# A new program end for an 8-core hybrid encoder kernel, and a residual buffer of its own for the sample tile

## Chip, cores and metric

The kernel runs on 8 cores of one Trainium2 chip, every core the same program on its own data. The metric is the device time in microseconds of the slowest core. Engines are named as in the profile: PE (TensorE matmul), PEld (its weight loads), DVE (VectorE), ACT (ScalarE), POOL (GpSimd), SP (SyncE, which here only issues DMAs).

## The reference, cut to what matters

Two layers run on 4 prompt sequences of 4096 rows and 8 sample streams of 16 rows, model width 1024. Layer A is a gated recurrence; layer B is sliding-window attention with 16 query heads of 64, 2 key/value heads, a sink per head and a SiLU gate. K and V are computed once, from the residual stream after layer A.

```python
def a_layer(x, conv_hist, h0, ...):
    u = rms_norm(x, norm_g) @ w_in
    xb, gate = u[..., :D_RNN], u[..., D_RNN:]
    xc, conv_new = causal_conv(xb, conv_hist, conv_w, conv_b)
    h, h_last = rglru(xc, h0, wa, ba, wx, bx, lam)
    y = (h * jax.nn.silu(gate)) @ w_out
    return x + y, conv_new, h_last
...
            k_new, v_new = shared_kv(x, *kv_p)
...
            q, gate = b_queries(x, b_norm, b_w_in, q_norm)
            o = swa_prompt(q, k, v, sinks)        # sample rows: swa_sample
            x = x + (o * jax.nn.silu(gate)) @ b_w_out
```

Each core takes half a prompt sequence (2048 rows plus what comes before it) and one sample stream of 16 rows.

## The kernel before

Layer A runs in steps `s` of one of 88 (block, channel) pieces, `NSTEP = 103` in all; every engine has its own instruction stream in this order. In its last blocks each step also makes one half (512 columns) of a 128-row tile m of the residual stream x1: PE multiplies HG by WoutA into PW or PG (L602), DVE adds that to the input rows in XR[m % 2] (L1065), SP stores the tile to DRAM as x1d (L409) and loads the next input rows (`load_xr`, L287 to L295). There are `NV` = 18 tiles; tile 17, the last, is the sample tile with `NS` = 16 rows. XR has two buffers, so tile 17 uses XR[1] after tile 15. Since x1d gets all 128 rows of it, POOL first fills that buffer with zeros (L1203), once tile 15's store has landed, and SP loads the 16 rows after that. On POOL's queue the loads of WoutB (`load_woutb`, L1108, converting to bf16) follow in the same steps.

Layer B runs in iterations `i` over the tiles: iteration i projects tile f = i (K, V, queries, gate), attends for tile a = i - 2 in four steps of four heads, and makes the output projection of tile o = i - 3. Iterations 0 to 2 are interleaved with the last steps of layer A (`IT_SP`, `IT_PE`, `IT_ACT`, `IT_DVE`); this is called the passage here. PE starts iteration 3 when all 36 adds into XR are done. Iterations 3 to 20 follow in a plain loop; the last three have no projection, and in iterations 19 and 20 the sample tile's 16 rows are attended and projected with instructions of full size.

An attention step is: PE scores into PS (L469), ACT exp (`expo`, L711), POOL multiply with the mask EAB into PTT (L1143), PE values into PV (L482, L484), DVE denominator, reciprocal, scaling into TMPO and multiplying by the gate SGB into OG (`attn`, L926 to L932). One bank pair PS and one bank PV serve all four steps. The gate is three ACT operations on P1 (L720 to L722) and a DVE multiply by P1 (L940). OG is transposed by DMA (L354) into OGT; PE then multiplies by WoutB into P1 (L502), DVE adds the residual (L936), SP stores (L386).

The semaphores that the diff touches: `s_x1st` (x1 tile stored), `s_xrz` (zeros written), `s_xrl` (XR loaded), `s_x1` (halves added), `s_sgb` (gate ready), `s_og` (OG quarters written), `s_ogt` (OG transposed), `s_wob` (output projection halves), `s_y` (residual halves), `s_i` (gate matmuls of layer A done).

Of the kernel before, what the change touches and what calls it, by code (L numbers as in the profile page):

```python
# [71 lines left out]
def build(seq=SEQ):  # L72
# [187 lines left out]
    def sp():  # L260
# [127 lines left out]
        for s in range(NSTEP):  # L388
            k, c = divmod(s, 8)
            if s < 8 * FULL0 + 8:  # L390
                for q in at(TURN_AT, s):
                    turn_x(q)
            if s == 4:
                load_consts()
            for q in at(XSL_AT, s):
# [4 lines left out]
            if s in JOB_LOAD:  # L400
                load_job(JOB_LOAD.index(s))
            if s == 3 + 3 * NJOB:
                load_xr(0)
                load_xr(1)
            ht = half_tile(s)
            if ht is not None and ht[2] == 1:
                m = 3 * (ht[0] - FULL0) + ht[1]
                e.wait_ge(s_x1, 2 * m + 2)
                e.dma_start(out=x1d[m * 128:(m + 1) * 128, :], in_=XR[m % 2][:, :]).then_inc(s_x1st[m % 2], 16)  # L409
            ht = half_tile(s - 1)  # L410
            if ht is not None and ht[2] == 1:
                m = 3 * (ht[0] - FULL0) + ht[1]
                if m + 2 < NV:
                    load_xr(m + 2)
            if s == PRO_SP:
                prologue()
            if s in IT_SP:
                iteration(IT_SP[s])
        for i in range(3, NV + 3):
# [13 lines left out]
    def pe():  # L433
# [204 lines left out]
        for i in range(3, NV + 3):  # L638
            iteration(i)

    def act():
# [186 lines left out]
        for i in range(3, NV + 3):  # L828
            iteration(i)

    def dve():
# [479 lines left out]
```

## Time and profile before

| | |
|---|---|
| three runs | 771.94, 774.49, 776.37 us; median 774.49 |
| profiled execution | 774.54 us, of which the span of the slowest core (core 1) is 773.5 |
| spans of the other cores | 764.5 to 772.3 us |
| mean granted clock | 0.918 to 0.927 on all cores |
| busy share of the span, core 1 | PE 78%, DVE 78%, ACT 70%, POOL 59%, PEld 39% |

A profile is one execution, and what is shown of it is the slowest core. Times are microseconds from the start of its span. A clock of 1 is 2.4 GHz for TensorE, 0.5 is 1.2 GHz.

### The profile page before, as it was taken

How to read it: one execution, taken by the hardware profiler on the slowest of the kernel's cores; microseconds unless marked ns; L12 is line 12 of the kernel's file. 1: busy time of each engine (PE TensorE's matmuls, PEld its weight loads, DVE VectorE, ACT ScalarE, POOL GpSimd, SP SyncE). 2: the span in 40 equal slices, each digit the busy share in tenths (PEclk: the TensorE clock that was granted, in tenths of full speed). 3: DMA queues.
4: the chain of work that ended last, by engine and by line, in shares of the span. 5: the costliest groups of instructions: out<-in, count | busy, mean ns of one | idle time of the engine just before them, and what ended most of it. 6: DMA issues, size and time to landing. Idle time of an engine off the chain costs nothing.

```text
span 773.5 us, 13220 instructions; the slowest of 8 cores (764.5 to 773.5 us)
## 1 busy us (share of the span) xinstructions
PE 602.3 (78%) x3509; PEld 298.7 (39%) x3509; DVE 602.6 (78%) x1191; ACT 541.7 (70%) x818; POOL 457.0 (59%) x449
## 2 busy tenths in 40 slices
PE   2564556676587799999987797789999989999664
PEld 0231223333244345555544443244444444444321
DVE  3575999999999999999988554278778867888743
ACT  3587969797888878887876545276777677766520
POOL 1233879686878767767665631356555555565461
PEclk9996977879889999999999799899999999999977
DMA  7973746576573607262613356854575556743321
GB/s 147 202 156 108 184 75 180 115 169 126 132 178 73 174 32 215 81 181 82 193 56 111 92 193 117 174 96 111 136 144 108 128 119 137 114 107 92 85 54 44
DMA packets 119617, 97.08 MB, mean 126 GB/s; under 512 B 97920, under 2 KB 99736, under 8 KB 119545
## 3 DMA queue, kind: packets, MB, share of 16 engines
q1 hardware_dynamic: 114361, 86.80, 44.5%
q0 software_dynamic: 5184, 9.44, 8.0%
q8 instruction: 31, 0.51, 0.3%
q14 instruction: 41, 0.34, 0.2%
HBM read 64.28 MB, written 18.19 MB: 107 GB/s over the span
## 4 chain that ended last, share of the span: by engine, by line
issue 23%; ACT 22%; PE 20%; DVE 19%; DMA 7%; POOL 7%; SPq 1%; DVEq 1%; ACTq 0%; POOLq 0%
PE P L495 5%; PE PW L602 4%; DVE TI L1014 4%; DMA XS<-xt 4%; PE P L502 3%; ACT A L804 3%; DVE TI L1035 2%; POOL PTT L1143 2%; ACT TI L774 2%; PE XP L571 2%; ACT XNK L654 2%; DVE SS L950 2%; DVE XNK L860 2%; ACT PE L711 2%; PE PG L585 2%
## 5 line engine op out<-in xcount | busy, mean ns | idle before, releaser
L1143 POOL TENSOR_TENSOR PTT<-PE,EAB 128x1024 bf16<-128x1024 f32 x68 | 147.8, 2182 | 116.6 <-ACT PE L711 107.3
L1014 DVE SCALAR_TENSOR_TENSOR TI<-XP,PVT,TI 128x384 f32<-128x384 f32 (+1 forms) x264 | 152.5, 596 | 23.6 <-ACT TI L774 21.8
L571 PE MATMUL XP<-XNT,WinX 128*128 128x387 bf16 (+1 forms) x704 | 150.3, 365 | 14.6 <-DMA XNT<-XNK 10.5
L711 ACT ACTIVATE PE<-PS,MNEG 128x1024 f32<-128x1024 f32 x68 | 75.3, 1108 | 79.3 <-PE PS L469 77.9
L1035 DVE TENSOR_TENSOR_SCAN TI<-LA,HC,TI 128x384 f32<-128x384 f32 (+1 forms) x88 | 101.2, 1150 | 12.1 <-POOL TI L1184 11.5
L1184 POOL TENSOR_TENSOR TI<-A,TI 128x384 f32<-128x384 f32 (+1 forms) x88 | 96.6, 1097 | 15.0 <-ACT A L804 14.9
L571 PEld LDWEIGHTS XP<-XNT,WinX 128*128 128x128 bf16 x704 | 75.2, 108 | 75.9 <-issue 41.5
L617 PE MATMUL GR<-XCb,WG 128*128 128x384 bf16 (+1 forms) x176 | 46.1, 347 | 72.5 <-POOL XCb L1159 36.6
L1174 POOL TENSOR_TENSOR A<-LA 128x384 f32<-128x384 f32 (+1 forms) x88 | 90.9, 1033 | 0.0
L1159 POOL CAST XCb<-TI 128x384 bf16<-128x384 f32 (+1 forms) x88 | 47.8, 543 | 63.0 <-DVE TI L1014 62.6
L1167 POOL TENSOR_TENSOR HG<-TI,SG 128x384 bf16<-128x384 f32 (+1 forms) x48 | 46.4, 966 | 63.8 <-DVE TI L1035 47.3
L774 ACT ACTIVATE TI<-XP,PVT 128x384 f32<-128x384 f32 (+1 forms) x88 | 58.5, 666 | 33.6 <-PE XP L571 18.5
L602 PE MATMUL PW<-WoutA,HG 128*128 128x512 bf16 (+1 forms) x264 | 65.5, 393 | 19.5 <-POOL HG L1167 12.0
L495 PE MATMUL P<-WinB,XNK 128*128 128x512 bf16 x320 | 78.1, 394 | 2.4 <-DVE X L936 1.1
L502 PE MATMUL P<-WoutB,OGT 128*128 128x512 bf16 x272 | 67.0, 403 | 6.4 <-DMA OGT<-OG 6.2
L585 PE MATMUL PG<-XNT,WinG 128*128 128x384 bf16 (+1 forms) x384 | 70.5, 329 | 0.0
L791 ACT ACTIVATE GR<-GR,BAH 128x384 f32<-128x384 f32 (+1 forms) x88 | 48.6, 552 | 26.9 <-PE GR L617 26.3
L797 ACT ACTIVATE LA<-GR,CH 128x384 f32<-128x384 f32 (+1 forms) x88 | 59.4, 675 | 5.8 <-DVE TI L1035 5.8
L932 DVE TENSOR_TENSOR OG<-TMPO,SGB 128x256 bf16<-128x256 f32 x68 | 56.9, 837 | 2.3
L940 DVE TENSOR_TENSOR SGB<-SGB,P 128x1024 f32<-128x1024 f32 x17 | 20.7, 1220 | 48.0 <-ACT SGB L722 48.0
L617 PEld LDWEIGHTS GR<-XCb,WG 128*128 128x128 bf16 x176 | 15.5, 102 | 98.7 <-issue 90.6
L585 PEld LDWEIGHTS PG<-XNT,WinG 128*128 128x128 bf16 x384 | 38.4, 101 | 25.2 <-issue 3.6
(154 smaller groups left out, 1113.6 us busy)
## 6 DMA issues: line engine op xcount, KB each, us to landing
XS<-xt SPq DMA_DIRECT2D x32, 512.0 KB, 5.3
x1d<-XR SPq DMA_DIRECT2D x18, 512.0 KB, 2.9
XR<-xt SPq DMA_DIRECT2D x17, 512.0 KB, 3.8
BST<-w_in_b SPq DMA_DIRECT2D x16, 512.0 KB, 6.2
XS<-x1d SPq DMA_DIRECT2D x9, 512.0 KB, 4.1
X<-x1d SPq DMA_DIRECT2D x9, 512.0 KB, 4.0
yp<-XS SPq DMA_DIRECT2D x8, 512.0 KB, 3.0
yp<-X SPq DMA_DIRECT2D x8, 512.0 KB, 3.0
```

Source lines behind the costliest of these rows:

```text
L495: ins = e.matmul(P[:, half * 512:(half + 1) * 512], xcol(kc), WinB[:, kc, c0 + half * 512:c0 + (half + 1) * 512], start=(kc == 0), stop=(k ...
L502: ins = e.matmul(P1[:, half * 512:(half + 1) * 512], v3(OGT)[:, kc, :], WoutB[:, kc, half * 512:(half + 1) * 512], start=(kc == 0), stop=( ...
L571: ins = e.matmul(XP[s % NXP][:, 0:n + 3], WinX[:, c, kc, :], XNT[k % 2][:, kc, X0 - 3:X0 + n], start=(kc == 0), stop=(kc == NCH - 1))
L585: ins = e.matmul(PG[j % 2][:, 0:n], WinG[:, cj, kc, :], XNT[kj % 2][:, kc, X0:X0 + n], start=(kc == 0), stop=(kc == NCH - 1))
L602: ins = e.matmul(out_bank(w)[0:n, :], HG[:, (8 * (kt - FULL0) + kc) % NHG, off:off + n], WoutA[:, kc, f * 512:(f + 1) * 512], start=(kc == ...
L711: e.activation(PX[st % 2][:, :], PS[:, :], AF.Exp, bias=MNEG[:, 0:1])._wait_ge(s_sc, g + 1).then_inc(s_exp, 1)
L774: e.activation(TI[:, s % NTI, 0:n], XP[s % NXP][:, 0:n], AF.Identity, bias=PVT[:, 32 + c:33 + c], scale=PVT[:, c:c + 1])._wait_ge(s_x, s + ...
L1014: e.scalar_tensor_tensor(TI[:, s % NTI, 0:n], XP[s % NXP][:, t:t + n], PVT[:, 8 * t + c:8 * t + c + 1], TI[:, s % NTI, 0:n], ALU.mult, ALU ...
L1035: ins = e.tensor_tensor_scan(t[:, 0:n], l[:, 0:n], t[:, 0:n], HC[:, cj:cj + 1], ALU.mult, ALU.add)
L1143: e.tensor_tensor(PTT[st % 2][:, :], PX[st % 2][:, :], EAB[:, st].rearrange("p r a j q -> p (r a j q)"), ALU.mult)._wait_ge(s_exp, g + 1). ...
L1174: e.tensor_tensor(A2[:, j % NA2, 0:n], LA[:, j % NLA, 0:n], LA[:, j % NLA, 0:n], ALU.mult)._wait_ge(s_ea, j + 1).then_inc(s_a2, 1)
L1184: e.tensor_tensor(TI[:, j % NTI, 0:n], A2[:, j % NA2, 0:n], TI[:, j % NTI, 0:n], ALU.mult)._wait_ge(s_ti, j + 1).then_inc(s_b, 1)
```

## The change

There are two parts.

In the passage, the sample tile gets a residual buffer of its own, XRS, placed over the region of XCb. POOL fills it with zeros at step 91, after the last gate matmul (`s_i`); SP loads the 16 rows at step 92. The wait for tile 15's store (`s_x1st`) moves from POOL to SP, ahead of the store of tile 17.

At the end, iterations 18, 19 and 20 are replaced by a written-out sequence for tile A = 16 and the sample tile S = 17. Even steps of A use PS and PV, odd ones P0 and PM. S makes its scores for all heads in one bank pair with 64 columns per matmul, one exp of 512 columns per partition, four POOL multiplies of 128 columns, and four DVE steps on 16 rows; it has its own OGS and OGTS (over XNK) and its output projection goes to P0. The order on every engine is new. POOL keeps iteration 18 and then does S. In full, for DVE:

```diff
@@ (declarations)
+    OGS, OGTS = XNK[0], XNK[1]
+    sb("PADT", [128, NCH * PITCH // 2 - D // 2])
+    XRS = sb("XRS", [128, D])
@@ sp
             if m == NV - 1:
-                e.wait_ge(s_xrz, 1)
-                e.dma_start(out=XR[m % 2][:NS, :], in_=xs[:, :]).then_inc(s_xrl[m % 2], 16)
                 return
...
+                if m == NV - 1:
+                    e.wait_ge(s_x1st[m % 2], 16 * (m // 2))
+                e.dma_start(out=x1d[m * 128:(m + 1) * 128, :], in_=xr_of(m)[:, :]).then_inc(s_x1st[m % 2], 16)
...
+            if s == 92:
+                e.wait_ge(s_xrz, 1)
+                e.dma_start(out=XRS[:NS, :], in_=xs[:, :]).then_inc(s_xrs, 16)
...
+        A, S = NV - 2, NV - 1
+        turn_og(A - 1)
+        ... (K2 and QNT transposes of S, stores of its K and V)
+        turn_og(A)
+        store_y(A - 1)
+        e.wait_ge(s_og, 4 * S)
+        e.wait_ge(s_kv, A)
+        e.wait_ge(s_gbb, A - 1)
+        e.dma_start_transpose(out=v3(OGTS)[:, :, 0:NS], in_=OGS[0:NS, :]).then_inc(s_ogts, 16)
+        store_y(A)
+        store_y(S)
@@ pe
-        for i in range(3, NV + 3):
+        for i in range(3, NV):
             iteration(i)
+        scores(0)
+        e.wait_ge(s_qn, S)
+        e.wait_ge(s_qsq, S)
+        scores(1)
+        scores(2)
+        values(0)
+        scores(3)
+        values(1)
+        e.wait_ge(s_ogt, 16 * (A - 1))
+        e.wait_ge(s_sgb, S)
+        out_proj(P1, OGT, 128, 0)
+        out_proj(P1, OGT, 128, 1)
+        values(2)
+        ... (scores of S: 8 matmuls of 64 columns into PS)
+        values(3)
+        ... (values of S, four groups, into P0, P0, PV, PM)
+        e.wait_ge(s_ogt, 16 * A)
+        out_proj(P1, OGT, 128, 0)
+        out_proj(P1, OGT, 128, 1)
+        e.wait_ge(s_ogts, 16)
+        out_proj(P0, OGTS, NS, 0)
+        out_proj(P0, OGTS, NS, 1)
@@ act
+        expo(0)
+        expo(1)
+        ... (gate of S: Exp)
+        expo(2)
+        ... (gate of S: Ln, Exp)
+        expo(3)
+        e.wait_ge(s_pt, 4 * (A - 1) + 3)
+        ... (exp of S, 2 x 256 columns per partition)
@@ dve
+        e.wait_ge(s_sgb, A)
+        e.wait_ge(s_ogt, 16 * (A - 1))
+        attn(PV, SGB[A % 3], OG, 128, 4 * (A - 1), 0)
+        attn(PM, SGB[A % 3], OG, 128, 4 * (A - 1) + 1, 1)
+        e.tensor_tensor(SGB[S % 3][:, :], SGB[S % 3][:, :], P1[:, :], ALU.mult)._wait_ge(s_sig, S).then_inc(s_sgb, 1)
+        attn(PV, SGB[A % 3], OG, 128, 4 * (A - 1) + 2, 2)
+        resid(A - 1, P1, 128, 0)
+        resid(A - 1, P1, 128, 1)
+        attn(PM, SGB[A % 3], OG, 128, 4 * (A - 1) + 3, 3)
+        e.wait_ge(s_sgb, S)
+        e.wait_ge(s_x1t[S % 3], 16 * (S // 3))
+        attn(P0, SGB[S % 3], OGS, NS, 4 * (S - 1), 0)
+        attn(P0[:, 512:D], SGB[S % 3], OGS, NS, 4 * (S - 1) + 1, 1)
+        attn(PV, SGB[S % 3], OGS, NS, 4 * (S - 1) + 2, 2)
+        attn(PM, SGB[S % 3], OGS, NS, 4 * (S - 1) + 3, 3)
+        resid(A, P1, 128, 0)
+        resid(A, P1, 128, 1)
+        resid(S, P0, NS, 0)
+        resid(S, P0, NS, 1)
@@ pool
-            ht = half_tile(s)
-            if ht is not None and 3 * (ht[0] - FULL0) + ht[1] == NV - 3 and ht[2] == 1:
-                e.wait_ge(s_x1st[(NV - 1) % 2], 16 * ((NV - 1) // 2))
-                e.memset(XR[(NV - 1) % 2][:, :], 0.0).then_inc(s_xrz, 1)
+            if s == 91:
+                e.wait_ge(s_i, NG)
+                e.memset(XRS[:, :], 0.0).then_inc(s_xrz, 1)
...
+        e.wait_ge(s_pvm, 4 * (NV - 3) + 3)
+        e.wait_ge(s_exp, 4 * (NV - 2) + 1)
+        for par in range(2):
+            for blk in range(2):
+                c0 = par * 256 + blk * 128
+                ins = e.tensor_tensor(PTT[0][:, c0:c0 + 128].rearrange("p (s j q) -> p s j q", s=4, j=2),
+                                      PX[0][:, c0:c0 + 128].rearrange("p (s j q) -> p s j q", s=4, j=2),
+                                      EAB[:, :, par, blk, :, 0:NS], ALU.mult)
+        ins.then_inc(s_pt, 1)
```

`attn` in the new end is the DVE part of an attention step as before, with the bank, the gate, the target and the number of rows n as arguments; its last operation, OG from TMPO and SGB, signals `s_og`.

## Rows read from the trace of the kernel before

**Rows 1.** Chain of waits, passage: start us, length us, what.

```profile
483.98 2.94 DMA x1d<-XR
487.03 0.96 POOL XR L1203
488.06 4.14 DMA XR<-xs
...
493.58 0.66 issue
...
494.85 6.12 PE P L495 x16
```

**Rows 2.** Timeline, passage: start us, us, engine, line, operation, tiles, [idle before <-releaser].

```profile
472.42 0.52 SPq L409 DMA_DIRECT2D x1d<-XR  x1
...
478.26 0.33 SPq L295 DMA_DIRECT2D XR<-xt  x1
...
483.35 1.23 DVE L976 TENSOR_TENSOR QN<-P,R 128x1024 bf16<-128x1024 f32 x1 [2.50 <-DMA QNT<-QN]
...
486.12 1.89 PE L602 MATMUL PW<-WoutA,HG 128*16 128x512 bf16 x8 [0.50 <-DVE XR L1065]
...
487.84 1.89 PE L602 MATMUL PG<-WoutA,HG 128*16 128x512 bf16 x8
...
498.13 1.06 ACT L722 ACTIVATE SGB<-SGB 128x1024 f32<-128x1024 f32 x1
...
501.34 1.11 ACT L711 ACTIVATE PE<-PS,MNEG 128x1024 f32<-128x1024 f32 x1 [2.15 <-PE PS L469]
```

**Rows 3.** Timeline, POOL and SP around step 91 and 92.

```profile
454.45 0.80 POOL L1167 TENSOR_TENSOR HG<-TI,SG 128x288 bf16<-128x288 f32 x1 [4.12 <-DVE TI L1037]
...
455.79 1.25 SPq L357 DMA_TRANSPOSE K2C<-KD  x1
```

**Rows 4.** Windows: busy us of PE, PEld, DVE, ACT, POOL, then PEclk, DMA share, GB/s.

```profile
492.00:494.00 2.00, 0.00 (x0) 0.00 (x0) 1.27 (x2) 0.00 (x0) 0.49 (x1) 0.80 1.11 301
```

**Rows 5.** Timeline of core 6, PE at the start of iteration 3.

```profile
486.01 0.40 PE L469 MATMUL PS<-QNT,K 64*128 64x256 bf16 x4 [3.12 <-DVE XR L1065]
486.33 3.63 PE L495 MATMUL P<-WinB,XNK 128*128 128x512 bf16 x16
```

**Rows 6.** DMA queues: packets, MB, share of 16 engines over the span.

```profile
q0 software_dynamic: 5184, 9.44, 8.0%
```

**Rows 7.** Timeline, end of the loop and iteration 18, core 1.

```profile
713.21 2.13 POOL L1143 TENSOR_TENSOR PTT<-PE,EAB 128x1024 bf16<-128x1024 f32 x1 [2.69 <-ACT PE L711]
713.23 2.39 DVE L932 TENSOR_TENSOR OG<-TMPO,SGB 128x256 bf16<-128x256 f32 x1
...
729.11 1.11 ACT L711 ACTIVATE PE<-PS,MNEG 128x1024 f32<-128x1024 f32 x1 [4.14 <-PE PS L469]
...
730.30 2.28 POOL L1143 TENSOR_TENSOR PTT<-PE,EAB 128x1024 bf16<-128x1024 f32 x1 [2.84 <-ACT PE L711]
...
730.73 1.22 SPq L354 DMA_TRANSPOSE OGT<-OG  x1
...
733.44 1.22 DVE L940 TENSOR_TENSOR SGB<-SGB,P 128x1024 f32<-128x1024 f32 x1 [2.84 <-ACT SGB L722]
...
735.10 5.51 PE L502 MATMUL P<-WoutB,OGT 128*128 128x512 bf16 x16
...
745.29 0.16 DVE L926 TENSOR_TENSOR SMO<-PV,SINKE 128x4 f32<-128x4 f32 x1 [0.48 <-PE PV L484]
...
746.16 0.42 DVE L932 TENSOR_TENSOR OG<-TMPO,SGB 128x256 bf16<-128x256 f32 x1
```

**Rows 8.** Chain of waits, the last of it.

```profile
761.32 3.09 DMA OGT<-OG
...
764.65 6.09 PE P L502 x16
770.76 0.69 DVE X L936
```

More of the change, by code:

```diff
@@ L240, in kvslots, with xr_of @@
                 VA[:, v % NAH], VAC if v == NV - 1 else VA[:, (v - 1) % NAH])
+    def xr_of(m):
+        return XRS if m == NV - 1 else XR[m % 2]
     def out_bank(w):
@@ L637, in pe, with scores @@
         e.wait_ge(s_sg, GF)
-        for i in range(3, NV + 3):
+        for i in range(3, NV):
             iteration(i)
+        A, S = NV - 2, NV - 1
+        K2c, K2p, VAc, VAp = kvslots(A)
+        K2s, K2sp, VAs, VAsp = kvslots(S)
+        def scores(st):
+            kvh = st // 2
+            P = PS if st % 2 == 0 else P0
+            if st >= 2:
+                e.wait_ge(s_exp, 4 * (A - 1) + st - 1)
+            elif st == 0:
+                e.wait_ge(s_exp, 4 * (A - 1))
+            for blk, Kt in ((0, K2p), (1, K2c)):
+                for par in range(2):
+                    c0 = par * 512 + blk * 256
+                    ins = e.matmul(P[:, c0:c0 + 256], Kt[64 * par:64 * par + 64, kvh, :],
+                                   v3(QNT[A % 3])[64 * par:64 * par + 64, 2 * st:2 * st + 2, :], start=True, stop=True)
+            ins.then_inc(s_sc, 1)
@@ new lines, in values @@
+        def values(st):
+            kvh = st // 2
+            g = 4 * (A - 1) + st
+            P = PV if st % 2 == 0 else PM
+            e.wait_ge(s_pt, g + 1)
+            if st == 0:
+                e.wait_ge(s_va, A + 1)
+                e.wait_ge(s_den, 3 * g)
+            elif st == 1:
+                e.wait_ge(s_kn, NV)
+                e.wait_ge(s_va, NV)
+                e.wait_ge(s_vout, 2)
+                e.wait_ge(s_sqk, NV)
+            else:
+                e.wait_ge(s_den, 3 * (g - 1))
+            for jj in range(4):
+                c0 = (jj % 2) * 512 + (jj // 2) * 128
+                e.matmul(P[:, jj * 65:(jj + 1) * 65], PTT[st % 2][:, c0:c0 + 128], VAp[:, kvh, :],
+                         start=True, stop=False)
+                ins = e.matmul(P[:, jj * 65:(jj + 1) * 65], PTT[st % 2][:, c0 + 256:c0 + 384],
+                               VAc[:, kvh, :], start=False, stop=True)
+            ins.then_inc(s_pvm, 1)
@@ new lines, in out_proj @@
+        def out_proj(P, T, n, half):
+            for kc in range(NCH):
+                ins = e.matmul(P[0:n, half * 512:(half + 1) * 512], v3(T)[:, kc, 0:n],
+                               WoutB[:, kc, half * 512:(half + 1) * 512], start=(kc == 0), stop=(kc == NCH - 1))
+            ins.then_inc(s_wob, 1)
+        e.wait_ge(s_qnt[A % 3], 16 * ((A + 2) // 3 if A % 3 else A // 3))
+        e.wait_ge(s_k2t[A % NAH], 16 * (A // NAH + 1))
+        scores(0)
+        e.wait_ge(s_qn, S)
+        e.wait_ge(s_qsq, S)
@@ new lines, in pe @@
+        scores(1)
[8 more added lines that the diff above has]
+        values(2)
+        e.wait_ge(s_qnt[S % 3], 16 * ((S + 2) // 3 if S % 3 else S // 3))
+        e.wait_ge(s_k2t[S % NAH], 16 * (S // NAH + 1))
+        e.wait_ge(s_k2c, 16)
+        e.wait_ge(s_exp, 4 * (A - 1) + 3)
+        for kvh in range(2):
+            for blk, Kt in ((0, K2sp), (1, K2s)):
+                for par in range(2):
+                    c0 = par * 512 + blk * 128 + kvh * 64
+                    ins = e.matmul(PS[:, c0:c0 + 64], Kt[64 * par:64 * par + 64, kvh, :],
+                                   v3(QNT[S % 3])[64 * par:64 * par + 64, 4 * kvh:4 * kvh + 4, 0:NS], start=True, stop=True)
```

85 lines of the change are left out of this document (75 added, 10 removed).

## The prediction, made before the changed kernel had run

> **What bounds the kernel now.** I read the clocks of all cores first (no die stands apart), then the chain that ended last in order of time, then the timeline in the two places that the diff touches: the passage from the recurrent layer to the attention layer (about 445 to 512 us) and the end (from 728 us). No engine is full in either; both are chains of single waits. In the passage the chain goes: store of tile 15 to x1d, POOL's memset of XR1, load of the sample rows into it, the last add, and only then TensorE's next iteration. The reader should see three pieces in a row, 2.94, 0.96 and 4.14 us, in which nothing computes, and after them the 16 matmuls of the query projection taking 6.12 us [rows 1], where another core needs 3.63 [rows 5]. Between the places run 15 iterations of 15.7 us on average, from 494.24 [rows 1] to 729.11 [rows 7], whose chain is circular (no step waits for a fixed time), so a shift in the passage should reach the end. At the end the chain is: transpose of the last OG, 16 matmuls at low clock, one add, store [rows 8].
>
> The sum is made against the profiled execution: span 773.5 us, time 774.54, so 1.04 lies outside the span. The median of the three runs is 774.49, so no correction is needed.
>
> **The passage.** *Buffer.* XRS needs neither tile 15's store nor tile 17's turn in XR1. The memset moves to POOL's step 91; its wait for all gate matmuls costs nothing, since the multiply before it already needs ScalarE's work after them. POOL idles 4.12 us before its operation at 454.45 [rows 3], and the 0.96 us memset [rows 1] ends there. If that cover were gone, it would cost 0.96. SP's new wait and load come just ahead of K2C's transpose at 455.79 [rows 3]; behind the wait are that transpose and the loads of X1 3 to 5 and of XR. The wait is over before SP gets there; the extra issue delays them some 0.4 us, and their readers come several us later: nothing.
>
> With the rows ready, the two adds of tile 17 wait for TensorE alone. Its two groups of eight run 486.12 to 489.73 [rows 2]; the add then takes 0.7, and the restart 0.66 after it [rows 1], so iteration 3 begins at 491.1 and not at 494.24: 3.1 gained.
>
> *What is given back.* POOL's memset stood ahead of the WoutB loads in POOL's queue. Without it the third and fourth load go out at about 473.3 and 475.2, right after the adds that they wait for, not after 487. There the store of tile 14 (issued 472.42) is under way, and SP is stuck on its landing until 478.26; behind it are the XR load and the transposes of K and QNT, and VectorE's QN waits 2.50 us for that QNT until 483.35 [rows 2]. The adds, then TensorE's last groups, come after QN. The software queue took 8.0% of 16 engines over 773.5 us for 36 equal loads [rows 6]: 1.7 us of all engines each. One of the two, interleaved with the store, delays it by about 1.8; the other falls mostly into a gap behind. Bounds: 0 (they fill holes) and 3.6 (both count). I take 1.8, as the second is issued when the store is half done.
>
> The Trainium skill, "DMA: Bandwidth & Descriptors", section "Issuing engines are not separate DMA queues", says that transfers from different issuers run on the same 16 engines and interleave; were POOL's queue separate, the term would be 0 and the total 1.8 better. No row before shows these two loads beside that store.
>
> *The clock.* TensorE idles from 489.7; the granted clock averages 0.80 in 492 to 494 [rows 4], so it falls in there, and the projection runs mostly at the 1.2 GHz level. Core 6 restarts after 3.12 us of idleness and stays full: 3.63 for the 16 [rows 5]. With the load gone the gap is 1.4 us, so I take full clock: 2.5 less on TensorE. Of it 2.1 is on the path, because ScalarE, whose exp at 501.34 waits for the next scores, is busy until 499.19 with the gate [rows 2]. Bounds 0 and 2.5 (the wait for QNT may open a gap of about 2 us before the last groups). Passage: 3.1 - 1.8 + 2.1 = 3.4 gained; bounds -0.5 and 5.6.
>
> **The end.** The loop stops after iteration 17; A is tile 16, S the 16-row sample tile, o=15 the tile before A. Removed for S: four exps of 1.11 and four POOL multiplies of 2.13, replaced by one half-size exp and four multiplies of 128 columns; S gets its own OG and P0. Moved: ScalarE runs A's first two exps before S's gate; DVE's gate multiply (SGB) comes after two attention steps. I walk it in the clock of the profile, from A's first exp at 729.11 [rows 7], which nothing new delays (its scores follow the same projection).
>
> ScalarE: exp 0 to 730.22, exp 1 to 731.35, gate Exp to 732.4; exp 2 needs POOL's first multiply, which ends at 732.58 [rows 7], so to 733.8; gate Ln and Exp to 736.05; exp 3 to 737.2.
> POOL: 730.30, then back to back from 732.6 and 734.8 to 736.9, the fourth from 737.2 to 739.4.
> DVE: o=15's OGT, issued at 730.73 [rows 7], lands after 3.1 [rows 8] at 733.85, which frees OG. One attention step is 1.3 us (745.29 to 746.58), its last operation, OG from TMPO and SGB, 0.42 of it. But at 713.23 that operation took 2.39, ending 0.28 after the POOL multiply of 713.21 to 715.34 [rows 7]. So it waits for a running multiply. Step 0's comes due at 734.9, within the third multiply: done 737.3. Step 1's comes due at 738.2, within the fourth: done 739.8. Gate multiply 1.22: 741.1, where it ended at 734.66 before, and P1 is free for o=15's output projection only now: 741.2, not 735.10 [rows 7].
>
> The rule for this is in the Trainium skill, "SBUF — State Buffer", section "Who interferes with whom": a DVE operation with two SBUF inputs waits for a GpSimd one that reads SBUF, for its whole length. By that rule, the row agrees; were there no lock, the gate multiply would end at 738.0 and the sum be about 3 better.
>
> From 741.2: 16 matmuls, TensorE nearly idle before, between 5.51 [rows 7] and 6.09 [rows 8], take 5.9: 747.1. Values 2: 747.6. Attention 2: 749.0. Two residual adds of 0.7 (they stand ahead of step 3 in DVE's queue): 750.4. Attention 3: 751.7, so A's OG is complete 5.1 later than the 746.58 of before [rows 7]. Meanwhile for S: scores 748.2; exp, between 0.56 (half of 1.11) and 1.11, take 0.65: 748.9; four multiplies of 128 columns, between 0.27 each (an eighth of 2.13) and 0.80 (the 128x288 row [rows 3]), take 0.5 each, nearer to the share: 751.0; values from 751.2, the first group ready before DVE is free. Four attention steps on 16 rows at the same 1.3 each: 756.9. Transpose 3.1 plus issue: 760.1. A's projection starts at 755.1 under this and ends between 758.8 and 761.3. S's projection from about 760.8 takes 3.63 at full clock (TensorE has worked five us by then) or 6.09; take 3.7: 764.5. Last add: 765.3. Before, the last add ends at 771.45 and the span 2.05 later [rows 8]: 767.3. The end gains 6.2. Bounds: 12.5 (no collision, all projections at 3.63: last add 759) and 2.5 (POOL's four at 0.8, S's projection at 6.09).
>
> If SP's order bit: the store of tile 15 and S's K and Q transposes stand before the OG transposes, but each is released earlier than what follows it. The output stores of A and S come after both: nothing.
>
> Sum: 774.5 - 3.4 - 6.2 = 764.9.
>
> **Rivals.**
> *End without collisions.* The OG operations slip between POOL's multiplies (0.2 us decides at 734.8) and the clock holds: end 12.5 gained, passage 3.4: 758.6. For it: a tenth of a us decides whether step 0's OG or the third multiply starts first. Against: step 1's still meets the fourth. Chance 0.17.
> *Passage gives nothing.* Both loads delay the store, the gap before the last groups drops the clock: +0.5, with 6.2 from the end: 768.8. Chance 0.18.
> *End gives little.* 2.5 with the passage's 3.4: 768.6. Chance 0.12.
> *The forward loads choke SP.* One mechanism: in a full DMA queue a transfer takes far longer. The store of tile 14 took 5.8 us against the 2.94 of tile 15's [rows 1, 2]. If it and the XR load and the transposes behind it each took another 2.9, with four in series, 11.6 would come against 3.1 and 6.2: 776.8 with the clock's 2.1 lost to the gap, slower. It decides from 9.3 us of delay on. Against: the loads are 3.4 us of DMA work in total, then they are over. Chance 0.03.
> *The change moves nothing*, as the end is paced by TensorE's low clock anyway and the passage's gain is eaten by QNT: within 2 us. Chance 0.03.
> The forecast itself: 0.47.
>
> **Numbers.** The likeliest case is 764.9, its own spread 762 to 768. The range of 759 to 769.5 takes in most of the three next cases and leaves out about 0.15. A measurement of this kernel tells about 0.5% (3.9 us) from no change. Faster by more than that: the forecast and the first three rivals, less a little at their slow edges, 0.92; within: 0.05; slower: 0.03.
>
> **What would show it.** In the profile after: POOL's memset before 454 and no wait for XRS; iteration 3's first scores 1 to 3 us earlier with the matmuls after them at 3.6; two WoutB loads near 474 and tile 16's XR load issued later than 5.8 after tile 14's store. In the end: OG operations of over 1 us twice before the gate multiply; o=15's projection 12 us after A's first exp and at low clock; A's OG complete about 22.6 after that exp, the last add 36 after. I am wrong if the gate multiply ends within 9 us of it, if the QNT landing moves by over 4, or if iterations 3 to 17 change their pace.

## The result, and the profile after

| | before | after |
|---|---|---|
| median of six runs | 774.89 us (771.94 to 813.44) | 768.43 us (761.03 to 797.13) |
| ratio, undisturbed runs | 1 | 0.9891, 95% interval 0.9848 to 0.9933 |
| profiled execution: time, span of the slowest core | 774.54, 773.5 (core 1) | 769.66, 768.3 (core 3) |
| spans of the other cores | 764.5 to 772.3 | 752.9 to 768.3 |
| span of a core, mean over eight cores and the undisturbed runs | 769.0 (16 runs, taken with experiments 1 to 4) | 758.2 (4 runs, standard error 1.0) |

The changed kernel is faster by about 8.4 us (0.0109 times 774.49; by the interval 5.2 to 11.8), where 9.6 were predicted. In two of its six runs (776.45 and 797.13 us) some cores were disturbed by a lower clock; such runs are left out of every ratio and mean span here, and the profile of experiment 3 is of such a run. The last line is used below, because the metric, as a maximum over eight cores, hides gains of 1 or 2 us in its own scatter. Its two figures were not taken together, and the one for the kernel before came out at 766.6, 768.4 and 768.7 when it was taken with other experiments, so their difference, 10.8, is less certain than the error of 1.0 says.

To compare the eight cores I read five lengths from each core's timeline, all defined by instructions that both kernels have: *restart*, from the issue of the first WoutB load to the first scores of iteration 3; *QN wait*, VectorE's idle time ahead of the last QN before them; *loop*, from those scores to tile A's first exp; *gate*, from that exp to the end of the gate multiply; *tail*, from that exp to the end of the last residual add. Means over eight cores of the profiled execution, core 1 in brackets:

| us | restart | PE idle before | QN wait | 16 projection matmuls | loop | gate | tail |
|---|---|---|---|---|---|---|---|
| before | 24.4 (25.5) | 3.7 (4.5) | 2.0 (2.5) | 5.4 (6.2) | 234.3 (234.9) | 5.6 (5.6) | 43.9 (42.3) |
| after | 24.7 (23.9) | 1.4 (1.4) | 4.2 (4.1) | 3.6 (3.6) | 234.5 (231.5) | 12.2 (11.5) | 35.3 (34.6) |

**The passage.** The timeline of core 1, the core of [rows 1] and [rows 2] (start us, length us, engine, line, operation, tiles, idle before and releaser):

```profile
442.42 0.95 POOL L1401 MEMSET XRS<- 128x1024 f32 x1
...
447.93 0.38 SPq L423 DMA_DIRECT2D XRS<-xs  x1
...
464.56 0.83 SPq L415 DMA_DIRECT2D x1d<-XR  x1
...
465.70 0.53 POOL L1307 DMA_DIRECT2D WoutB<-w_out_b  x1 [3.65 <-DVE XR L1224]
...
467.80 0.53 POOL L1307 DMA_DIRECT2D WoutB<-w_out_b  x1 [1.56 <-DVE XR L1224]
...
469.28 0.33 SPq L299 DMA_DIRECT2D XR<-xt  x1
...
477.07 1.23 DVE L1132 TENSOR_TENSOR QN<-P,R 128x1024 bf16<-128x1024 f32 x1 [4.07 <-DMA QNT<-QN]
...
484.83 0.40 PE L508 MATMUL PS<-QNT,K 64*128 64x256 bf16 x4 [1.39 <-DVE XRS L1224]
485.16 3.63 PE L534 MATMUL P<-WinB,XNK 128*128 128x512 bf16 x16
...
489.47 1.10 ACT L846 ACTIVATE PE<-PS,MNEG 128x1024 f32<-128x1024 f32 x1
```

The memset stands 42 us ahead of the restart, nothing waits for XRS, TensorE restarts 1.39 us after its last work and its 16 matmuls take 3.63 us instead of the 6.12 of [rows 1]. The two WoutB loads go out beside the store of tile 14, and QN's wait for QNT is 4.07 us instead of the 2.50 of [rows 2]. The last row is the second exp of iteration 3, 4.64 us after the first scores; before, it came 7.10 after them (501.34 in [rows 2], the scores at 494.24).

**The end.** The same core, from tile A's first exp; it answers to [rows 7]:

```profile
716.29 1.11 ACT L973 ACTIVATE PE<-PS,MNEG 128x1024 f32<-128x1024 f32 x1 [4.04 <-PE PS L694]
...
721.34 0.16 DVE L1270 TENSOR_TENSOR SMO<-PV,SINKE 128x4 f32<-128x4 f32 x1 [3.45 <-DMA OGT<-OG]
...
721.92 2.12 POOL L1342 TENSOR_TENSOR PTT<-PE,EAB 128x1024 bf16<-128x1024 f32 x1
...
722.21 2.12 DVE L1276 TENSOR_TENSOR OG<-TMPO,SGB 128x256 bf16<-128x256 f32 x1
...
724.28 2.12 POOL L1342 TENSOR_TENSOR PTT<-PE,EAB 128x1024 bf16<-128x1024 f32 x1 [0.24 <-ACT PE L973]
...
725.23 1.46 DVE L1276 TENSOR_TENSOR OG<-TMPO,SGB 128x256 bf16<-128x256 f32 x1
...
726.61 1.21 DVE L1287 TENSOR_TENSOR SGB<-SGB,P 128x1024 f32<-128x1024 f32 x1
...
727.96 5.25 PE L723 MATMUL P<-WoutB,OGT 128*128 128x512 bf16 x16 [4.75 <-DVE SGB L1287]
...
736.82 0.42 DVE L1276 TENSOR_TENSOR OG<-TMPO,SGB 128x256 bf16<-128x256 f32 x1
...
750.21 0.68 DVE L1280 TENSOR_TENSOR X<-X,P 16x512 f32<-16x512 f32 x1 [1.05 <-PE P L723]
```

Both OG operations collide with a POOL multiply: the first ends 0.29 us after the multiply of 721.92, the second 0.29 after that of 724.28. The gate multiply ends at 727.82, 11.5 after the exp, and the output projection of tile 15 starts at 727.96, 11.7 after it. Three cores end the gate multiply so, 11.5 after the exp, and five 12.6 after it: on one of these, core 3, the transposed OG lands 7 us after the exp instead of 5, step 0's OG (739.26 below) meets the fourth multiply, and step 1's is free. On those five the last OG of tile 15, in the loop, had met a multiply too (2.3 us) and held up its own transpose.

The chain of waits that ended last, on core 3 (start us, length us, what); it answers to [rows 8]:

```profile
739.26 2.23 DVE OG L1276
...
744.08 4.91 PE P L723 x16
...
753.16 3.06 DMA OGT<-OG
...
756.47 9.10 PE P L723 x32
```

The stretched OG is on it, and the projections of tile A and the sample tile run as one row of 32 matmuls behind tile A's transpose.

**The loop on the slowest core.** Cores 2 and 3 ended last although their passage and end are like the others'. The windows of two cores over the same 120 us (busy us of PE, PEld, DVE, ACT, POOL; PEclk, DMA share, GB/s):

```profile
core 1: us, PE busy (x) PEld busy (x) DVE busy (x) ACT busy (x) POOL busy (x), PEclk, DMA share, GB/s
...
520.00:640.00 120.00, 112.99 (x805) 54.36 (x806) 94.91 (x200) 85.27 (x110) 68.25 (x32) 1.00 0.57 124
...
core 3: us, PE busy (x) PEld busy (x) DVE busy (x) ACT busy (x) POOL busy (x), PEclk, DMA share, GB/s
...
520.00:640.00 120.00, 120.00 (x744) 55.23 (x743) 79.45 (x178) 81.96 (x102) 61.75 (x29) 0.81 0.50 117
```

On core 3 TensorE is never idle, its granted clock is 0.81, and it completes fewer instructions (744 against 805). Its loop takes 243.9 us and core 2's 242.7; the mean of the six others is 231.6. Without these 12 us the slowest core would be core 7 with 763.4.

### The profile page after: what moved, and what is told of

Read it like the earlier page. It is cut to its first block, busy times and chain, and to the rows that moved or that the text cites. A ratio compares the mean times of both kernels' runs of the same rounds, so it can differ in the third digit from the quotient of the medians.

```text
span 768.3 us, 13190 instructions; the slowest of 8 cores (752.9 to 768.3 us)
## 1 busy us (share of the span) xinstructions
PE 611.1 (80%) x3501; PEld 300.2 (39%) x3501; DVE 595.8 (78%) x1191; ACT 539.0 (70%) x815; POOL 449.3 (58%) x449
## 4 chain that ended last, share of the span: by engine, by line
PE 34%; ACT 20%; DVE 17%; issue 16%; DMA 6%; POOL 5%; SPq 2%; DVEq 1%; ACTq 0%; POOLq 0%
PE P L534 11%; PE P L541 6%; PE PW L641 4%; DVE TI L1170 4%; DMA XS<-xt 3%; ACT A L939 3%; DVE TI L1191 2%; ACT XNK L789 2%; ACT LA L932 2%; ACT TI L909 2%; PE XP L610 2%; PE PS L508 2%; ACT L939 2%; PE PG L624 2%; PE P L723 2%
## 5 line engine op out<-in xcount | busy, mean ns | idle before, releaser
L1342 POOL TENSOR_TENSOR PTT<-PE,EAB 128x1024 bf16<-128x1024 f32 x64 | 137.4, 2152 | 117.2 <-ACT PE L846 114.5
L846 ACT ACTIVATE PE<-PS,MNEG 128x1024 f32<-128x1024 f32 x60 | 66.6, 1109 | 67.8 <-PE PS L508 66.2
L1191 DVE TENSOR_TENSOR_SCAN TI<-LA,HC,TI 128x384 f32<-128x384 f32 (+1 forms) x88 | 97.6, 1109 | 12.2 <-POOL TI L1383 11.5
L534 PE MATMUL P<-WinB,XNK 128*128 128x512 bf16 x320 | 84.7, 419 | 1.1 <-DVE XS L1092 0.5
L1366 POOL TENSOR_TENSOR HG<-TI,SG 128x384 bf16<-128x384 f32 (+1 forms) x48 | 46.4, 966 | 62.0 <-DVE TI L1191 47.4
L624 PE MATMUL PG<-XNT,WinG 128*128 128x384 bf16 (+1 forms) x384 | 67.8, 319 | 0.0
L541 PE MATMUL P<-WoutB,OGT 128*128 128x512 bf16 x224 | 57.5, 416 | 1.3 <-DMA OGT<-OG 1.3
L534 PEld LDWEIGHTS P<-WinB,XNK 128*128 128x128 bf16 x320 | 31.1, 104 | 43.3 <-issue 31.7
L1088 DVE TENSOR_TENSOR OG<-TMPO,SGB 128x256 bf16<-128x256 f32 x60 | 46.4, 773 | 2.1
```

The source lines that it names most:

```text
L534: ins = e.matmul(P[:, half * 512:(half + 1) * 512], xcol(kc), WinB[:, kc, c0 + half * 512:c0 + (half + 1) * 512], start=(kc == 0), stop=(k ...
L541: ins = e.matmul(P1[:, half * 512:(half + 1) * 512], v3(OGT)[:, kc, :], WoutB[:, kc, half * 512:(half + 1) * 512], start=(kc == 0), stop=( ...
L624: ins = e.matmul(PG[j % 2][:, 0:n], WinG[:, cj, kc, :], XNT[kj % 2][:, kc, X0:X0 + n], start=(kc == 0), stop=(kc == NCH - 1))
L1191: ins = e.tensor_tensor_scan(t[:, 0:n], l[:, 0:n], t[:, 0:n], HC[:, cj:cj + 1], ALU.mult, ALU.add)
L1342: e.tensor_tensor(PTT[st % 2][:, :], PX[st % 2][:, :], EAB[:, st].rearrange("p r a j q -> p (r a j q)"), ALU.mult)._wait_ge(s_exp, g + 1). ...
```

## The experiments

All ratios are against the kernel before, on the same chip; "cores" is the change of the mean core span against the same runs of before (standard error of each mean 0.3 to 0.8; the difference of the two means is given).

| | ratio, 95% interval | cores | restart | QN wait | loop | gate | tail |
|---|---|---|---|---|---|---|---|
| 1 end only | 0.9914, 0.9882 to 0.9945 | -7.4 | 25.5 | 2.3 | 236.2 | 12.1 | 35.7 |
| 2 passage only | 0.9982, 0.9957 to 1.0008 | -2.4 | 25.1 | 4.7 | 232.7 | 5.6 | 43.9 |
| 3 loads late | 0.9850, 0.9824 to 0.9876 | -11.7 | 22.3 | 1.7 | 233.4 | 11.5 | 35.1 |
| 4 gate multiply first | 0.9887, 0.9859 to 0.9916 | -11.2 | 24.5 | 4.0 | 234.5 | 10.7 | 34.6 |
| 5 scaling in PSUM, end | 0.9851, 0.9801 to 0.9901 | -11.2 | 24.0 | 3.9 | 232.9 | 10.8 | 34.0 |
| 6 scaling in PSUM, all | 0.9748, 0.9709 to 0.9786 | -18.2 | 23.7 | 3.7 | 227.6 | 9.1 | 33.1 |
| 7 end reordered | 0.9847, 0.9807 to 0.9887 | -13.1 | 24.6 | 4.2 | 232.0 | 10.2 | 31.7 |
| 8 = 7 and 3 | 0.9813, 0.9775 to 0.9852 | -14.8 | 22.6 | 2.4 | 233.2 | 10.2 | 31.9 |
| 9 = 6, 7 and 3 | 0.9732, 0.9696 to 0.9767 | -20.5 | 22.6 | 2.6 | 228.7 | 7.9 | 30.8 |
| 10 = 9, values ahead | 0.9715, 0.9692 to 0.9737 | -23.1 | 22.4 | 1.8 | 229.7 | 7.9 | 27.5 |

### 1 and 2: each part alone

```diff
 # 1: the new end with the passage of before
+            if ht is not None and 3 * (ht[0] - FULL0) + ht[1] == NV - 3 and ht[2] == 1:
+                e.wait_ge(s_x1st[(NV - 1) % 2], 16 * ((NV - 1) // 2))
+                e.memset(XR[(NV - 1) % 2][:, :], 0.0).then_inc(s_xrz, 1)
 # 2: the kernel before with XRS
+            if s == 91:
+                e.wait_ge(s_i, NG)
+                e.memset(XRS[:, :], 0.0).then_inc(s_xrz, 1)
```

> The new end alone; the passage as before the change. My theory (the end carries the gain, the passage's start gives nothing): from tile A's first exp to the last add 35 us on the average of the cores, as in the changed kernel, against 44 before; ratio 0.987 to 0.992. From the first WoutB load to the first scores of iteration 3 24.4 us as before, and the projection behind them again 5 to 6.4 us on most cores. Rival (the passage carries half or more): ratio 0.995 or more.

> The new buffer for the sample rows alone; the end as before. My theory: the two WoutB loads that go out early cost what the missing memset and load give, so the first scores of iteration 3 come 24 to 25.5 us after the first WoutB load, as before, but the matmuls after them take 3.63, worth about 2 us: ratio 0.996 to 0.999. Rival A (my prediction's sizes, 1.8 lost of 3.1): 22.7 us and ratio 0.995. Rival B (nothing at all): ratio 1.000.

The end alone measured 0.9914 (6.7 us), the passage alone 0.9982 (1.4 us, its interval 3.3 faster to 0.6 slower). In mean core spans they are 7.4 and 2.4 us, together 9.8, against 10.8 (error at least 1.0) for both at once: as far as this can tell, the parts add. The passage alone fits my theory (restart 25.1, ratio in 0.996 to 0.999); its interval excludes rival A's 0.995 and not rival B's 1.000, so in the metric the gain of the passage is not shown, only in the mean core spans. The end alone restarted 1 us later than the 24.4 expected, which was not followed. In the end-only run the old chain is there again, on core 1:

```profile
485.91 0.95 POOL L1396 MEMSET XR<- 128x1024 f32 x1 [18.42 <-DMA x1d<-XR]
...
490.29 0.68 DVE L1218 TENSOR_TENSOR XR<-XR,PW 16x512 f32<-16x512 f32 x1 [6.52 <-DMA XR<-xs]
...
492.24 0.61 PE L505 MATMUL PS<-QNT,K 64*128 64x256 bf16 x4 [5.64 <-DVE XR L1218]
```

In the passage-only run core 1 shows the worst case of what the early loads cost:

```profile
470.95 0.53 POOL L1119 DMA_DIRECT2D WoutB<-w_out_b  x1 [3.84 <-DVE XR L1076]
...
472.68 0.53 POOL L1119 DMA_DIRECT2D WoutB<-w_out_b  x1 [1.20 <-DVE XR L1076]
...
479.18 0.33 SPq L298 DMA_DIRECT2D XR<-xt  x1
480.85 1.23 SPq L377 DMA_TRANSPOSE QNT<-QN  x1
...
485.46 1.23 DVE L984 TENSOR_TENSOR QN<-P,R 128x1024 bf16<-128x1024 f32 x1 [7.59 <-DMA QNT<-QN]
```

QN waits 7.59 us there, the restart comes 29.7 us after the first load instead of 25.5 before, and core 1 is the slowest of that execution.

### 3: the third and fourth WoutB load held back

The only edit against the changed kernel is a wait on POOL for tile 15's store, so that these loads go out where they did before, without the memset:

```diff
+                    if s == NG + K_SCAN + 1:
+                        e.wait_ge(s_x1st[(NV - 1) % 2], 16 * ((NV - 1) // 2))
                     e.wait_ge(s_x1, 30 + s - NG - K_SCAN)
```

> The changed kernel with one wait more: POOL holds the third WoutB load, and so all behind it, until tile 15's x1 store has landed, as the memset's wait did before. If the early loads delay tile 14's store and the QNT transpose: QN waits 2.5 us or less for QNT, the first scores of iteration 3 come 21.5 to 22.5 us after the first WoutB load on the average of the cores (24.7 in the changed kernel), and the time falls by 2 to 3 us against it, ratio to before about 0.986. Rival (QNT is late for another reason): 24 to 25 us, no gain.

Core 1:

```profile
467.00 0.56 SPq L415 DMA_DIRECT2D x1d<-XR  x1
...
471.97 0.33 SPq L299 DMA_DIRECT2D XR<-xt  x1
...
477.45 1.23 DVE L1132 TENSOR_TENSOR QN<-P,R 128x1024 bf16<-128x1024 f32 x1 [2.17 <-DMA QNT<-QN]
...
481.97 3.17 POOL L1307 DMA_DIRECT2D WoutB<-w_out_b  x6 [17.48 <-DMA x1d<-XR]
```

QN's wait falls from 4.2 to 1.7 us (means) and the restart comes 2.5 us sooner; cores 4 to 7 alone give a restart of 22.0 and a wait of 1.7. This is what the early loads give back, shown by the one edit that moves them. In time it is smaller than the 2 to 3 us expected: mean core span 0.8 us less than the changed kernel's with an error of 1.1, and experiment 8 against 7, the same edit again, 1.8 with an error of 0.8. The ratios of each pair overlap.

### 4 and 5: the collisions

Experiment 4 moves the gate multiply one place up, between the two attention steps. Experiment 5 leaves the order and lets the OG operation read PSUM: the scaling writes PV in place instead of TMPO (TensorE then waits for `s_og` where it waited for `s_den`).

```diff
 # 4
         attn(PV, SGB[A % 3], OG, 128, 4 * (A - 1), 0)
+        e.tensor_tensor(SGB[S % 3][:, :], SGB[S % 3][:, :], P1[:, :], ALU.mult)...
         attn(PM, SGB[A % 3], OG, 128, 4 * (A - 1) + 1, 1)
-        e.tensor_tensor(SGB[S % 3][:, :], SGB[S % 3][:, :], P1[:, :], ALU.mult)...
 # 5
-            e.tensor_tensor(T_[0:n, :].rearrange("p (j d) -> p j d", j=4), O3[:, :, 0:64],
+            e.tensor_tensor(O3[:, :, 0:64], O3[:, :, 0:64],
...
-            e.tensor_tensor(OGx[0:n, st * 256:(st + 1) * 256], T_[0:n, :], G[0:n, st * 256:(st + 1) * 256],
+            e.tensor_tensor(OGx[0:n, ...].rearrange("p (j d) -> p j d", j=4), O3[:, :, 0:64],
+                            G[0:n, ...].rearrange("p (j d) -> p j d", j=4),
```

> The changed kernel with the gate multiply of the sample tile moved ahead of attention step 1 on VectorE. If the two OG operations that wait for POOL's multiplies set the start of tile 15's output projection: it starts 2 to 2.5 us earlier after tile A's first exp (12.4 in the changed kernel's average), and the last add comes 33 us after that exp instead of 35.3; time 2 us less. Rival: the start is set by ScalarE's gate chain or TensorE, so it moves by less than 1 us, or what is won there is lost at attention step 1, which now comes 1.2 later: last add at 35.

> The changed kernel with the attention output scaled in place in PSUM in the new end, so that the OG operation has one input from PSUM and one from SBUF; TensorE waits for OG where it waited for the scaling. Lock theory (the operation waits for POOL's multiply because both its inputs are in SBUF): every OG operation of the end takes 0.45 us or less, also beside a multiply; the gate multiply ends about 9 us after tile A's first exp and not 12.2, the output projection of tile 15 starts by 9.5, and the last add comes about 32.5 us after the exp instead of 35.3. Rival (the operation waits for something else of POOL's or for a semaphore): OG operations of 1.5 to 2.2 us remain and the gate multiply ends at 11.5 to 12.6.

Core 1 of experiment 4, then of experiment 5:

```profile
731.31 2.21 DVE L1276 TENSOR_TENSOR OG<-TMPO,SGB 128x256 bf16<-128x256 f32 x1
...
733.45 1.21 DVE L1286 TENSOR_TENSOR SGB<-SGB,P 128x1024 f32<-128x1024 f32 x1
```

```profile
725.06 8.66 POOL L1342 TENSOR_TENSOR PTT<-PE,EAB 128x1024 bf16<-128x1024 f32 x4 [2.62 <-ACT PE L973]
...
731.81 0.42 DVE L1275 TENSOR_TENSOR OG<-PV,SGB 128x256 bf16<-128x256 f32 x1
...
733.15 0.42 DVE L1275 TENSOR_TENSOR OG<-PM,SGB 128x256 bf16<-128x256 f32 x1
```

In experiment 4 step 0's OG still collides, and the gate multiply stands behind it: it ends 11.3 us after the exp on six cores, and 9.2 on the two (4 and 6) where the transposed OG landed 2 us sooner and step 0 met the third multiply instead of the fourth. So tile 15's projection starts 1.5 us sooner (mean, 11.0 after the exp instead of 12.4) and not 2 to 2.5; it takes 5.8 us there instead of 5.3, tile A's OG is complete 1.0 sooner, and the tail gains 0.7. Theory and rival each had a part of this. In experiment 5 POOL multiplies from 725.06 to 733.72 without a break, and both OG operations run in the middle of it in 0.42 us; the gate multiply ends 10.8 after the exp on every core, 1.4 earlier, and the tail falls with it (35.3 to 34.0). The 9 and 32.5 expected were not reached, because tile 15's last OG, which the loop still makes the old way, met a multiply on all eight cores (2.3 us) and its transpose landed 7 us after the exp; in experiment 6, where it takes 0.42, the gate multiply ends at 9.1. That the operations fell to 0.42 beside a running multiply settles that POOL's multiply stretched the operation, and that it did so through the second input in SBUF. The Trainium skill, "SBUF — State Buffer", section "Who interferes with whom", says that a VectorE instruction with at most one SBUF input does not contend with GpSimd; these two rows agree.

### 6: the same edit in the loop too

```diff
-                    e.wait_ge(s_va, a + 1)
-                e.wait_ge(s_den, 3 * g)
+                    e.wait_ge(s_va, a + 1)
+                e.wait_ge(s_og, g)
 # and the two operations of attn in the loop as in experiment 5
```

> The same in the loop as well, for all 64 attention steps. Lock theory: no OG operation over 0.5 us anywhere, VectorE's busy time falls by some 20 us, the end is as in the run before. In the loop the chain passes one of these waits in some iterations, so 0 to 8 us less over the 15 iterations. Rival: TensorE's values now wait for OG and not for the scaling, 0.45 us later in each of 64 steps, and the loop grows by up to 10 us.

Groups of VectorE by form (busy us, mean ns of one, then idle us), of the changed kernel and of experiment 6:

```profile
L1088 DVE TENSOR_TENSOR OG<-TMPO,SGB 128x256 bf16<-128x256 f32 x60 | 46.4, 773 | 2.1
L1276 DVE TENSOR_TENSOR OG<-TMPO,SGB 128x256 bf16<-128x256 f32 x4 | 3.5, 875 | 0.1
L1276 DVE TENSOR_TENSOR XNK<-TMPO,SGB 16x256 bf16<-16x256 f32 x4 | 1.6, 412 | 0.1
```

```profile
L1087 DVE TENSOR_TENSOR OG<-PV,SGB 128x256 bf16<-128x256 f32 x60 | 25.4, 424 | 2.1
L1084 DVE TENSOR_TENSOR PV<-PV,SMO 128x256 f32<-128x256 f32 x60 | 25.9, 432 | 2.1
```

The 60 operations of the loop take 25.4 us instead of 46.4 (1.4 per iteration less), and the scaling costs in PSUM 8 ns more than to SBUF (432 against 424). Of 21 us on VectorE about 5 reach the path: the loop takes 227.6 against 232.9 in experiment 5. In mean core spans this edit of the loop is worth 7.0 us, about as much as the whole new end (7.4), and the change under study had nothing to do with it.

### 7 to 10: the end in another order

Experiment 7 takes the gate multiply between the two attention steps as in experiment 4, lets TensorE issue all of tile A's values and the sample tile's scores before tile 15's output projection, puts that tile's residual adds behind three of the sample tile's steps, and gives tile A's transposed OG a buffer of its own. 8 adds experiment 3's wait, 9 also experiment 6's PSUM operand.

```diff
 # 7, TensorE
-        e.wait_ge(s_ogt, 16 * (A - 1))
-        e.wait_ge(s_sgb, S)
-        out_proj(P1, OGT, 128, 0)
-        out_proj(P1, OGT, 128, 1)
         values(2)
         ... (scores of S)
         values(3)
+        e.wait_ge(s_ogt, 16 * (A - 1))
+        e.wait_ge(s_sgb, S)
+        out_proj(P1, OGT, 128, 0)
+        out_proj(P1, OGT, 128, 1)
 # 10, TensorE: the values of S in four groups t, against 9
         for t, P in ((0, P0[:, 0:512]), (1, P0[:, 512:D]), (2, PV), (3, PM)):
+            if t == 3:
+                (wait for s_ogt and s_sgb, out_proj of tile 15: moved here)
```

> The changed kernel with the gate multiply after attention step 0, TensorE making values 2, the sample scores and values 3 ahead of tile 15's output projection, tile A's OG transposed into a buffer of its own (XNK2), and the residual adds of tile 15 after the sample tile's step 2. If the end is set by everything being queued behind that projection: tile A's OG is complete about 14.5 us after its first exp and not 22, the sample tile's about 21, and the last add comes 28 to 30 us after the exp, 5 to 7 less than 35.3; time 755 to 761 on undisturbed cores. Rival (three output projections at low clock set the end): the last add at 33 or later, since TensorE idles just as long before each.

> The reordered end and the WoutB loads held back together. If the two are independent: first scores 22.3 us after the first WoutB load, last add 28 to 30 us after tile A's first exp, ratio to before 0.976 to 0.980. Rival (a gain in the passage is given back in the loop): ratio as the reordered end alone.

> The changed kernel with the scaling in PSUM in loop and end, the reordered end and the WoutB loads held back. If the three gains lie in different stretches they add: first scores of iteration 3 at 22.4 us after the first WoutB load, loop 227.6 us, last add 30 us or less after tile A's first exp; ratio to before 0.962 to 0.969, 746 to 751 us. Rival (the loop's gain and the loads' overlap, or the output projections at low clock set the end anyway): ratio 0.970 or more.

> All together, with one order changed on TensorE: the values of the sample tile for its heads 0 to 11 now stand ahead of tile 15's output projection, and only those of heads 12 to 15 behind it. In the run before it, on core 1, VectorE idled 3.84 us until the sample tile's first values at 726.33, which stood behind the 4.99 us of that projection, while their input from POOL was ready at 722.28. Theory: this is what kept the reordered end at 30.8 us after tile A's first exp instead of 28: the projection starts about 1.5 later (12.1 after the exp instead of 10.6) and ends about 1.5 later, but VectorE's three attention steps on 16 rows run beside it instead of after it, so the residual adds that free P1 come 2.5 earlier and the last add 28.3 after the exp (mean over the cores); passage and loop as before; ratio 0.969 to 0.973. Rival: TensorE's own chain (48 matmuls, mostly at the low clock) sets the end, and the later start of the projection is added to it: last add 31.5 to 32.3 after the exp, ratio 0.974 or above.

Experiment 7's tail is 31.7 us, not the 28 to 30 expected, 8's ratio lies just above its 0.976 to 0.980, and 9's ratio and time missed their ranges (0.962 to 0.969) from above, on the side of its rival: 0.9732 can't be told from experiment 6's 0.9748 in the metric (in mean core spans it is 2.3 us better). The reason stood in a row of VectorE; core 1 of experiment 7, then of 9:

```profile
733.17 5.99 PE L726 MATMUL P<-WoutB,OGT 128*128 128x512 bf16 x16
...
739.61 0.15 DVE L1273 TENSOR_TENSOR SMO<-P,SINKE 16x4 f32<-16x4 f32 x1 [3.68 <-PE P L766]
```

```profile
721.41 4.99 PE L726 MATMUL P<-WoutB,OGT 128*128 128x512 bf16 x16
...
726.85 0.15 DVE L1272 TENSOR_TENSOR SMO<-P,SINKE 16x4 f32<-16x4 f32 x1 [3.84 <-PE P L766]
```

VectorE waits 3.7 to 3.8 us for the sample tile's first values, which stand in TensorE's queue behind 16 matmuls at the low clock, while POOL had their input ready. Experiment 10 moves three of the four groups ahead of these matmuls. On core 1:

```profile
727.11 0.21 PE L765 MATMUL P<-VAC,PTT 128*16 128x65 bf16 x1 [0.94 <-POOL PTT L1427]
...
727.81 0.15 DVE L1273 TENSOR_TENSOR SMO<-P,SINKE 16x4 f32<-16x4 f32 x1 [0.23 <-PE P L767]
...
728.51 4.71 PE L726 MATMUL P<-WoutB,OGT 128*128 128x512 bf16 x16
...
733.50 3.63 PE L726 MATMUL P<-WoutB,XNK 128*128 128x512 bf16 x16
...
738.79 3.61 PE L726 MATMUL P<-WoutB,XNK 128*16 128x512 bf16 x16 [1.66 <-DMA XNK<-XNK]
```

The idle time is 0.23, the projection starts 2.5 us later than in 9 (1.5 were expected), and the tail is 27.5 instead of 30.8. Something else changed with it: tile A's projection (733.50) no longer follows a gap of 3.9 us on TensorE and takes 3.63 us on all eight cores, where it took about 5.2 in 9. Little of that reaches the end, since the last projection now waits 1.1 to 1.7 us for the sample tile's transposed OG: it starts 23.2 us after the exp (mean), and with 5.2 us tile A's would have ended at 23.5, an estimate from its start at 18.3. In mean core spans 10 is 2.6 us better than 9; the ratios, 0.9715 and 0.9732, overlap. With a median of 751.52 us (before on the same chip: 773.97) it is the best version found, by the mean core spans and not by the metric.

## Why the prediction was right and where it was wrong

The time was forecast well within the interval: 764.9 over 774.54 is a ratio of 0.9876, measured 0.9848 to 0.9933. But 768.8 and 768.6, the times of two rivals, lie in that interval too (0.9926 and 0.9923), so the time alone decides little. The parts were forecast less well.

*XRS and its memset.* As predicted: no wait for them, restart gap 1.39 for a predicted 1.4. The 3.1 us were about right for the core they were read from and too much for the others: with the loads held back, core 1 restarts 3.6 us sooner than before, the mean core 2.2. The chain of [rows 1] was that of the core with one of the longest gaps (4.5 us; the mean is 3.7).

*What is given back.* This term and the one before it are the step that was off, both by size. It was put at 1.8 us, one of two loads. The mechanism is shown by experiment 3, and on core 1 the size is 2.1 (restart 23.9 against 21.9), but it is 2.5 on the mean core (restart 24.7 against 22.3, QN wait 4.2 against 1.7), and QN waited up to 5.5 in the changed kernel and 7.6 in experiment 2. Taken with the term before it, the restart was to come 1.3 sooner; it came 1.6 sooner on core 1 and 0.3 later on the mean core. On the mean core all that the removed chain brought was given back. I had laid all of the delay on the store. On the mean core the time from tile 14's store to the XR load behind it grew from 4.9 to 5.9 us, and from there to QN from 5.4 to 6.6: the transposes behind the store were delayed as much as the store. On core 1 the XR load even went out 4.7 us after the store, not later than the 5.8 of before, which I had named as a sign.

*The clock.* Right: 3.63 us for the 16 matmuls on all eight cores, in every kernel with XRS, and 5.3 to 6.3 in experiment 1. Of the 2.5 us 2.1 were to reach the path. The second exp of iteration 3 comes 4.64 after the first scores on all eight cores; before it was 7.10 on core 1 and 6.2 on the mean core, so 2.5 and 1.6 reach that exp. How much of it reaches the end is open: the loops of experiment 2 and before differ by 1.6, but loops of like kernels scatter by as much. The length of the gap does not tell by itself: in the kernel before, core 4 idled 2.60 us and took 5.31 for the 16 matmuls, core 6 idled 3.12 and took 3.63. The passage as a whole was put at 3.4 and measured 1.4 in the metric (3.3 at the edge of its interval) and 2.4 in mean core spans.

*The end.* The walk held step by step on core 1 and two others, where step 0 meets the third multiply and step 1 the fourth. On the other five the gate multiply was late by another road: tile 15's last OG met a multiply, its transpose landed 2 us later than walked, and only step 0 met one (the fourth). The times came out alike: gate multiply 12.0 after the exp (measured 11.5 to 12.6), projection of tile 15 12.1 (11.7 to 13.1), one attention step 1.3 (in experiment 7 its 16-row form repeats every 1.28). Core 1's OG was complete 20.9 after the exp and not 22.6: the projection started 0.4 sooner than walked and took 5.25 instead of 5.9, and the small steps behind it took 0.5 less. The tail is 34.6 for a predicted 36.2. The gain was put at 6.2 against core 1 of before, whose tail (42.3) was the second shortest of the eight. On the mean core it is 8.5 (43.9 to 35.3), in experiment 1's metric 6.7. The end gained more than forecast and the passage less; that the two errors cancel was luck, and it is why the total came out near.

*The rivals.* "End without collisions" is refuted by the two stretched OG rows on core 1 and by a gate of 11.5 to 12.6 on all eight cores. Removing the collisions in the end alone (experiment 5) was worth 1.4 us, far from the 6.3 that this rival put on collisions and clock together. "End gives little" put 2.5 us on the end; the end alone gave 6.7 (4.3 to 9.1), which refutes it. "Passage gives nothing" is half of what happened: the delay was there, but the clock held. Its 0.5 us slower lies inside the interval of experiment 2, and only the mean core span (2.4 less, error 0.5) speaks against it. "The forward loads choke SP" needed 9.3 us of delay, which were not reached; the longest is 5.1, on one core of experiment 2. "The change moves nothing" is refuted by the interval.

*What was not foreseen* is the 12 us longer loop of cores 2 and 3. I had named a change of pace in iterations 3 to 17 as a sign of error. The edit does not cause it by itself: six cores run the same loop in 231.6 us, the other kernels with the same passage show 0.81 in the loop only once (below), in experiment 3 the same two cores stood at 0.81 from 280 to 430 us, in layer A, where no edit reaches, and the kernel's fastest run is 761.03. Loops of 238 to 241 us at a mean clock of 0.99 to 1.00 stand in experiment 1 (cores 6 and 7) and experiment 4 (cores 2 and 3); their cause was not followed. Why the low clock came to these two cores is open.

## What to carry to other kernels

Before a wait is removed, list the transfers that stood behind it in its queue and what is under way where they will now start: a 3 us wait had held two loads away from a store and two transposes, and releasing them cost on the mean core all that its removal brought ahead of the restart. Read such a term on every core, not on the slowest alone, which is selected for its longest gaps. When an end is written out by hand, look in VectorE's and ScalarE's rows for idle time whose releaser is an engine that had its input ready; here three groups of small matmuls moved ahead of a long projection gave 3.3 us of tail.

## What the runs showed of the hardware beyond that

One operand in PSUM freed 60 VectorE operations from POOL's multiplies: 773 to 424 ns each, while the scaling costs 432 ns in PSUM and 424 to SBUF. An operation on 16 partitions took 412 ns where the one on 128 takes 424, so four attention steps on 16 rows (1.28 us each in experiment 7) cost 5.1 us, about what they cost on 128.

The granted clock stood at 0.81, neither 0.5 nor 1, in every window of 10 us from 510 to 650 on cores 2 and 3 of the changed kernel, with TensorE busy all the time, while cores 0 and 1 of the same die showed 1.00 with 112 to 113 us of 120 busy. In experiment 3 cores 2 and 3 had 0.81 from 280 to 430 us, and cores 0 and 1 in the window from 660 to 700; no other core of these twelve profiles had less than 0.9 in a 40 us window between 300 and 420 or between 500 and 700. All three times it was a pair of neighbours. The Trainium skill, "TensorE: Matmul & The Clock Gate", section "Seeing it yourself", tells of a current limit that takes a whole die to 13/16 of the full clock. The 0.81 of this case agrees with that level; the reach does not, as two of the four cores kept the full clock.
